# Two query weight tiles loaded as one of 1024 columns, and shift tiles cut by rows instead of columns

### Which function is being tuned?

```python
c_act = jax.nn.silu(c)
mod = c_act @ w_ada[l] + b_ada[l]                       # w_ada 2048 x 6144
shift, scale, gate = jnp.split(mod, 3, axis=-1)
h = rms_norm(x, norm_g[l]) * (1.0 + scale[:, None, :]) + shift[:, None, :]
z = h @ w_in[l]                                         # w_in 2048 x 5376
q, k, v, g_attn, u, v_s, g_sgu = jnp.split(z, splits, axis=-1)   # q: 1024 columns
attn = sliding_window_sink_attention(q, k, v, attn_sinks[l]) * jax.nn.silu(g_attn)
sgu = chunked_spatial_gating(u, v_s, ...) * jax.nn.silu(g_sgu)
y = jnp.concatenate([attn, sgu], axis=-1) @ w_out[l]
x = x + gate[:, None, :] * y
return rms_norm(x, final_g)
```

### What was edited?

Shift tiles become 1024 columns wide and half as many rows deep: the same bytes in the same buffers, seen through `wide`. The two query tiles become one tile `q` of 1024 columns in two buffers that are made neighbours by a new order of the ring, loaded in four quarters of four row chunks each. The first gate tile `g0` is loaded one step later, since its buffer now holds half of `q`.

```diff
-    ring = [part(ring_a, s * 16384, [16, 512], BF16) for s in range(4)]
+    ring = [part(ring_a, s * 16384, [16, 512], BF16) for s in (0, 2, 1, 3)]
+    qw = part(ring_a, 0, [16, 1024], BF16)
...
-    tiles = [("sc0", 1, ()), ("q0", 0, ()), ("sc1", 3, ()), ("q1", 2, ()),
+    tiles = [("sc0", 1, ()), ("q", 0, ()), ("sc1", 3, ()),
...
-             ("ga0", 1, ((pe_ada, 7),)), ("ga1", 5, ((pe_ada, 8),)), ("g0", 0, ((pe_ada, 9),)),
+             ("ga0", 1, ((pe_ada, 7),)), ("ga1", 5, ((pe_ada, 8),)), ("g0", 0, ((pe_ada, 10),)),
...
-        src_of["sh%d" % j] = wcol(wada_d, 512 * j)
+        src_of["sh%d" % j] = wcol(wada_d[1024 * (j % 2):1024 * (j % 2) + 1024], 1024 * (j // 2), 1024)
...
-        src_of["q%d" % j] = wcol(win_d, 512 * j)
...
+    src_of["q"] = wcol(win_d, 0, 1024)
+    def wide(w):
+        return w.rearrange("p a b -> p (a b)").rearrange("p (a b) -> p a b", a=8)
...
-                e.dma_start(out=ring[slot], in_=src_of[name]).then_inc(d_ring[slot], 16)
+                out = wide(ring[slot]) if name[:2] == "sh" else ring[slot]
+                e.dma_start(out=out, in_=src_of[name]).then_inc(d_ring[slot], 16)
...
-                e.dma_start(out=ring[slot][:, 4 * j:4 * j + 4],
+                e.dma_start(out=(qw if name == "q" else ring[slot])[:, 4 * j:4 * j + 4],
                             in_=src_of[name][:, 4 * j:4 * j + 4]).then_inc(d_quarter[name][j], 16)
...
-                load_quarter("q0", j)
-                load_quarter("q1", j)
+                load_quarter("q", j)
...
+            def shift_tile(t, first, last):
+                w = wide(tile("sh%d" % t))
+                for kc in range(8):
+                    for c in range(2):
+                        r, j = 32 * (kc % 4), 2 * (t // 2) + c
+                        m = mm(bank(6, p=(r, r + 32)), cact[:, 8 * (t % 2) + kc, 4 - j:36 - j], w[:, kc, sl(c, 512)],
+                               first and kc < 4 and c == 0, last and kc >= 4 and c == 1)
+                m.then_inc(pe_ada, 1)
...
-                w = tile(name)
+                w = qw[:, :, sl(int(name[1]), 512)] if name in ("q0", "q1") else tile(name)
...
             def part_of(j, g):
-                w = tile("q%d" % (g // 4))
-                e.wait_ge(d_quarter["q%d" % (g // 4)][j], 16)
+                w = qw
+                e.wait_ge(d_quarter["q"][j], 16)
...
-                        m = mm(bank(b), w[:, kc, sl(g % 4)], hT[:, kc, 128 + h * 512:640 + h * 512],
+                        m = mm(bank(b), w[:, kc, sl(g)], hT[:, kc, 128 + h * 512:640 + h * 512],
...
-                    row("sh%d" % j, cact, 6, j, j == 0, False)
+                    shift_tile(j, j == 0, False)
...
-                    row("sh3", cact, 6, 3, False)
+                    shift_tile(3, False, True)
```

More of the change, by code:

```diff
@@ L262, in build_nc @@
              ("w2", 1, ((pe_g, done(GS0 + 3)),)), ("w3", 0, ((pe_g, done(OUT0 - 1)),))]
-    QUARTERED = ("q0", "q1", "u0", "ga0")
+    QUARTERED = ("q", "u0", "ga0")
     d_quarter = {name: [sem("d_%s_%d" % (name, j)) for j in range(4)] for name in QUARTERED}
```

### What does the profiler show before the change?

How to read it: one execution, slowest core, us unless ns; L and a number is a source line. 1 busy time by engine, 2 the same in 40 slices (tenths; PEclk the granted TensorE clock), 3 DMA queues, 4 the chain that set the end, 5 groups by cost and what they waited for, 6 DMA issues and landing times.

```text
span 555.8 us, 9075 instructions; the slowest of 8 cores (550.6 to 555.8 us)
## 1 busy us (share of the span) xinstructions
PE 494.7 (89%) x2938; PEld 233.7 (42%) x2938; DVE 279.7 (50%) x524; ACT 187.8 (34%) x535; POOL 133.4 (24%) x154
## 2 busy tenths in 40 slices
PE   0245899969999999999999999999999998999992
PEld 0242444334444466444444444444444443444440
DVE  1343414636100026655565665767668646765543
ACT  0656460010000015265642433445553533122121
POOL 6121600000000023001001011203003535577661
PEclk9999799979999999999999999999999999999998
DMA  8999999999999999999997984196999940644414
GB/s 213 218 261 262 159 155 156 152 159 148 165 150 147 159 136 144 162 153 159 160 157 114 112 120 75 22 132 95 180 158 225 179 153 18 251 186 153 151 77 152
DMA packets 61922, 85.13 MB, mean 153 GB/s; under 512 B 1546, under 2 KB 58018, under 8 KB 58548
## 3 DMA queue, kind: packets, MB, share of 16 engines
q0 software_dynamic: 56048, 55.61, 74.0%
q1 hardware_dynamic: 4644, 28.36, 14.5%
q10 hardware_dynamic: 1184, 0.57, 0.6%
HBM read 131.69 MB, written 8.45 MB: 252 GB/s over the span
## 4 chain that ended last, share of the span: by engine, by line
PE 68%; DMA 18%; DVE 4%; issue 3%; POOL 2%; ACT 2%; another core or an unknown queue 1%; DVEq 0%; ACTq 0%; POOLq 0%; SPq 0%
PE pp L892 66%; DMA ring<-w_ada 6%; DMA ring<-w_out 4%; DMA aT<-x 4%; DMA hTa<-ln_g 2%; PE pp L1010 1%; DMA hTa<-x 1%; ACT vn L505 1%; POOL hTa L483 1%; DVE hTa L636 1%; DVE aT L633 1%; ACT cacta L621 0%; POOL sb_rstd L404 0%; POOL aT L457 0%
## 5 line engine op out<-in xcount | busy, mean ns | idle before, releaser
L892 PE MATMUL pp<-hTa,ring 128*128 128x512 bf16 x768 | 175.8, 386 | 2.2 <-DVE hTa L633 1.9
L892 PE MATMUL pp<-ring,aT 128*128 128x512 bf16 x512 | 113.3, 379 | 3.5 <-DVE tnha L636 1.7
L892 PEld LDWEIGHTS pp<-hTa,ring 128*128 128x128 bf16 x768 | 74.2, 99 | 96.6 <-issue 16.5
L892 PEld LDWEIGHTS pp<-ring,aT 128*128 128x128 bf16 x512 | 49.1, 98 | 62.5 <-issue 6.1
L578 ACT ACTIVATE sb_P<-sb_P,sb_rden 128x128 bf16<-128x128 bf16 x128 | 40.9, 390 | 91.1 <-DVE sb_rden L777 91.0
L892 PE MATMUL pp<-ring,hTa 128*128 128x512 bf16 x256 | 57.2, 379 | 0.0
L587 ACT ACTIVATE sb_P<-pp,sb_nmax 128x129 bf16<-128x129 f32 x128 | 45.5, 370 | 30.5 <-DVE sb_nmax L770 30.5
L483 POOL TENSOR_TENSOR hTa<-hTa 128x512 f32<-128x512 f32 x31 | 50.8, 1661 | 15.9 <-DMA hTa<-x 12.3
L621 ACT ACTIVATE cacta<-hTa 128x512 bf16<-128x512 f32 x32 | 20.2, 631 | 68.3 <-POOL hTa L483 65.9
L892 PEld LDWEIGHTS pp<-ring,hTa 128*128 128x128 bf16 x256 | 24.2, 98 | 30.6 <-issue 2.7
L938 PE MATMUL pp<-sb_ident,aT 128*128 128x128 bf16 x144 | 15.2, 290 | 22.6 <-DVE aT L633 22.6
(11 more groups left out here) (136 smaller groups left out, 533.7 us busy)
## 6 DMA issues: line engine op xcount, KB each, us to landing
ring<-w_ada POOLq DMA_DIRECT2D x9, 2048.0 KB, 39.8
ring<-w_in POOLq DMA_DIRECT2D x5, 2048.0 KB, 45.2
aT<-x SPq DMA_DIRECT2D x9, 1024.0 KB, 11.2
ring<-w_out POOLq DMA_DIRECT2D x4, 2048.0 KB, 29.3
hTa<-x SPq DMA_DIRECT2D x8, 1024.0 KB, 5.4
y<-hTa SPq DMA_DIRECT2D x7, 1024.0 KB, 4.2
ring<-w_in POOLq DMA_DIRECT2D x12, 512.0 KB, 46.4
vn<-w_ada POOLq DMA_DIRECT2D x3, 2048.0 KB, 53.3
```

Of the source, the lines that this page charges most:

```text
L892: return e.matmul(out, lhsT=lhs, rhs=rhs, start=start, stop=stop)
```

### How fast was the old version?

| | before |
|---|---|
| median of 3 runs | 560.33 us |
| profiled execution, time | 557.3 us |
| its span, slowest core (7) | 555.8 us |
| TensorE matmul busy | 494.7 us (89%) |
| VectorE, ScalarE, GpSimd busy | 279.7, 187.8, 133.4 us |
| GpSimd's DMA queue | 56048 packets, 55.61 MB, 74.0% of 16 engines |
| all DMA | 85.13 MB, mean 153 GB/s |

### What was expected?

Loads were taken to set the pace, TensorE waiting on the fourth scale tile. 1.1 us for its earlier landing plus 2.7 at even chance for the clock gave likeliest 2.4 less: 557.9 us, range 555.0 to 560.9.

### What happened to the run time?

Run time went down by 0.72%.

The changed kernel took 557.21 us, median of 8 runs, beside 560.93 us for the kernel before on the same chip. The ratio is 0.9928 (95% interval 0.9902 to 0.9954). In a later comparison on another chip it was 554.94 us against 557.47 us, ratio 0.9957 (0.9942 to 0.9973). Some executions in which one die ran at a lower clock (up to 645 us) are left out of these ratios, which compare all the others and not the two medians, so they can differ a little from the medians' quotient.

The account below looks back on a forecast made before the run.

Parts of the forecast that it names:

- the earlier scale tile: Fourth scale tile, behind 3 MB of q taking 20 us: should land about 1.1 us earlier, moving the end with it.
- The term for the clock: Matmuls after the long gap before the fourth scale tile: two short gaps may avoid some 2.7 us, about even chance.
- The loads set the pace from 60 to 115 us: In the changed stretch TensorE uses up what has landed; DMA moves 154 GB/s; the fourth scale tile's 5.41 us wait counts.
- Nobody waits for the shift tiles, so they gain nothing: From the fourth scale tile to the shift tiles TensorE waits for no load, so wider shift rows gain nothing.
- Double rows are about 5% quicker, so the scale tile lands 1.1 us earlier: q loads: a straight line gives 12.6 ns per double row against 13.3 for two, ahead of the fourth scale tile.
- The stage that begins at 97 us waits up to 2 us more for the joined quarter, and that is absorbed: Stage begun at 97.3 may wait 2 us for the joined q quarter; absorbed, as TensorE had 5.4 us to spare.
- The split gap may save 2.7 us of low clock: The joined quarter's wait splits the 5.4 us gap before the fourth scale tile; may avoid some 2.7 us, even chance.

### Why was the prediction right, and which steps failed?

**The main cause of the gain is the fourth shift tile, which landed too late on part of the cores before and hardly ever does now.** TensorE wants it 73.6 us after the first u matmul. In the kernel before that is 134.65 + 73.6 = 208.2 us on the average of the eight cores, and the tile landed at 208.2 too: on each core it was a matter of chance. Three cores of the profiled execution waited 0.89 to 2.15 us for it. In three traces with narrow shift rows 11 of 24 cores waited. With shift tiles of 1024 columns the four of them and kv took 58.6 us instead of 60.8, the tile landed 1.5 to 3.7 us ahead of its use on average in each of four traces, and of 32 cores one waited, 0.30 us. With the shift tiles alone changed, the mean time fell from 557.8 to 556.3 us (ratio 0.9970, 0.9946 to 0.9994). A kernel with narrow rows throughout, but with half of the first shift tile not loaded, lost the same wait and gained 1.0 us (557.4 to 556.4, ratio 0.9981, 0.9964 to 0.9998). So an earlier landing gains about as much without wide rows. That kernel also moved 1 MB less, but in its trace the other stretches kept their length: 21.4 us from the fourth scale tile to the first u matmul (21.2 before) and 339.9 us from the correction to the end (340.1). The average core gains alike in both, 0.9 and 0.8 us, near the 0.6 us that the late tile added on average to the stretch from the first u matmul to the correction (78.0 us before, 77.4 without a wait).

The time is that of the slowest core, and there a late tile can cost more than its wait. In a kernel where only the waits for the query quarters were joined, the slowest core of the trace waited 2.25 us and then ran its next four groups at the lower clock, 4.2 us more. In executions without a trace the cause of a long core isn't on record, but their number is: the slowest core's span was 557 us or more in 11 of 54 executions of the kernel before, in 1 of 38 of the four kernels with wide shift tiles, and in none of 11 with half of the first shift tile not loaded.

**The second part of the gain is the query tile in wide rows.** Alone it took 556.6 us in the mean beside 557.8, a ratio of 0.9982 whose interval just reaches 1 (0.9961 to 1.0002). Over all cores of all executions it is clear: the average core's span fell by 1.9 us, 1.6 us when the 0.3 us more outside the span is taken off. Where all of it is gained stays open. The traces show 0.4 us between the first query quarter and the fourth scale tile; the first u matmul began at 134.2 us on average in the three traces with wide query rows and at 135.1 in the five with narrow ones, where 0.3 of the 0.9 us may be what is lost outside the span. In the changed kernel on the second chip both parts together gave 2.4 us in the mean time (557.4 to 555.0).

**The forecast time held, 557.9 us in a range of 555.0 to 560.9 against a measured 557.21, but partly by other causes than it named.** It summed 1.1 us for the earlier scale tile and 2.7 us at even chance for the clock, 2.4 us in all, and nothing for the shift tiles. Measured in the mean time, the query tile alone gained 1.1 us, the shift tiles alone 1.5 us, and the joined wait alone, which should have kept the clock up, nothing. The term for the clock (1.3 us at even chance) didn't come, and the shift tiles that were left out gained about as much: that the two errors cancel is luck. Point by point:

- *The loads set the pace from 60 to 115 us.* This held: the wait for the fourth scale tile was there on all eight cores before, 1.9 to 5.4 us.
- *Nobody waits for the shift tiles, so they gain nothing.* This step failed: their gain was put at nothing and measured 1.5 us in the mean time, the main cause. It was read from core 7 alone, where the fourth shift tile landed 3.4 us ahead of its use; cores 0, 3 and 5 of the same execution waited 1.02, 2.15 and 0.89 us for the fourth shift tile and core 1 waited 0.67 us for the first.
- *Double rows are about 5% quicker, so the scale tile lands 1.1 us earlier.* The rate was about right, also where it was not applied: the shift tiles gained 60.8 to 58.6 us, 4% over a stretch whose 9 MB include the unchanged kv. For the query tile the traces show less than the term: from the landing of the first quarter to that of the scale tile it was 54.0 us before, and 54.0, 53.4 and 53.3 in the three traces with wide query rows, on average 0.4 us less instead of 1.1. Only 2 MB of query rows lie in that stretch; the third MB loads beside x, where nothing was seen of it. The mean time of the query tile alone did fall by the 1.1 us forecast, so part of that gain was not where the prediction put it. The Trainium skill, "DMA: Bandwidth & Descriptors", section "Why small descriptors are slow (HBM only)", gives a fixed overhead of about 3 cycles for each packet, beside one cycle for each 32 bytes. An estimate from that page is 35 cycles for a packet of 1 KB and 67 for one of 2 KB, 4% less for the same bytes. The traces agree with it: 2.2 us of 60.8 on the shift tiles, and 0.4 us on the 2 MB of query rows, which take 13.6 us at 154 GB/s.
- *The stage that begins at 97 us waits up to 2 us more for the joined quarter, and that is absorbed.* This held: five cores waited 1.2 to 2.1 us there for the load and a sixth 0.8 us for VectorE, and the wait for the scale tile fell from 3.8 to 2.1 us on average.
- *The split gap may save 2.7 us of low clock.* It did so on core 7, which the prediction had looked at, where the 16 and 8 matmuls ran at the higher clock after the change (granted clock 1.00 instead of 0.50). It failed as a term of the sum: from the work on the fourth scale tile to the first u matmul the cores took 21.2 us on average before and 21.1 after, and with only the joined wait added the kernel took 557.7 us in the mean beside 557.8, ratio 1.0001 (0.9977 to 1.0025).

The changed kernel took 0.9957 of the time before on one chip and 0.9928 on another, and the two halves alone multiply to 0.9952. The intervals of the two chips overlap (0.9942 to 0.9973 and 0.9902 to 0.9954); why the second figure is the lower one stays open.

### What carries over to other kernels?

"Nobody waits for this load" must be read on every core, and the spare time measured, not only the wait: in one execution the same tile landed 3.4 us ahead of its use on one core and 2.15 us behind it on another, and the slowest core sets the time. Here 4% of the shift tiles' DMA time paid because that load ran just in time. A ratio of the slowest core's time can hide a gain that the mean over all cores shows: both should be read. A term for the clock taken from one core's trace is one draw; its mean over the cores should be read before it enters a sum.

### What did the runs show of the hardware that was not expected?

With the same tiles, bytes and order, loads that cast float32 to bfloat16 in rows of 1024 columns took 2.2 us less of 60.8 than in rows of 512, while packets of GpSimd's queue fell from 56048 to 49840. A wait of 2 us has no fixed price: after 2.15 us on one core of the kernel before, the second 16 matmuls took 1.07 us (granted clock 1.00), and after 2.25 us on one core of the kernel where only the waits for the query quarters were joined the same 16 took 1.88 us (0.50). Kernels whose query tile comes in wide rows spent 1.85 us outside the slowest core's span, the others 1.55; the cause of these 0.3 us stays open.
